# Expert products with longer moving sides, and splits three units ahead

## What was changed

Stage D: one product takes both activation parts, 2 x 192 columns, under one load of the high weights, and a second one the high part under the low weights. The two halves land side by side in a bank; ScalarE copies one, VectorE adds the other, gelu follows a step later, and the multiplication with the gates a step after the result was at hand. Two pairs of banks alternate.

Stage UP: activations become the stationary side and 512 columns of weights the moving side. Each unit has ten products where it had 24. The 192 tokens' high parts and the last 64 columns' mates are packed in 384 columns (h0, both, l0), so that one product with `both` serves the high part of tokens 128 to 191 and the low part of the same 64 at once; the halves are added at the end with a selection matrix (SEL). The results lie token-major in all eight banks, both halves of the width at a time, so the activations of a k-tile are split once and not twice.

Splits of weights are issued three units ahead up to stage D, four from there on; before, four throughout. The buffers of the gathered rows, the output and the tables move (SBUF addresses, not sizes), SPARSE0 delays the sparse work by eight steps, and the transposes of the result at the end fall away.

```diff
-NS, LA, NB = 6, 4, 3
-SPARSE0 = 36
+NS, LA, NB = 6, 3, 3
+SPARSE0 = 44
...
+def lead(u):
+
+    if u < U["D"]:
+        return (u + LA,)
+    return (u + LA, u + LA + 1) if u == U["D"] else (u + LA + 1,)
+
+
...
-def up_stage(tasks, need, unit, ev):
+def up_stage(tasks, need, unit):
 
     for v in range(256):
-        need(v)
-        unit(U["UP"] + v, v)
-        ev(v)
+        if v % 2 == 0:
+            need(v // 2)
+        unit(U["UP"] + v, v // 2, v % 2)
         tasks.tick()
...
-            ahf, alf = sb("ahf", 4096, at=ph), sb("alf", 4096, at=ph)
-            ah3 = ahf[:, :].rearrange("p (k t) -> p k t", k=16)
-            al3 = alf[:, :].rearrange("p (k t) -> p k t", k=16)
-        AHt, ALt = sb("ah", 4096, FR), sb("al", 4096, FR)
-        AH = AHt[:, :].rearrange("p (k t) -> p k t", k=16)
-        AL = ALt[:, :].rearrange("p (k t) -> p k t", k=16)
+            aaf = sb("aaf", 8192, at=ph)
+        aa = sb("aa", 8192, FR)
+        AA = aa[:, :].rearrange("p (s k t) -> p s k t", s=2, k=16)
+        AH, AL = AA[:, 0], AA[:, 1]
+        ah3, al3 = [aaf[:, i * 4096:(i + 1) * 4096].rearrange("p (k t) -> p k t", k=16) for i in range(2)]
...
-        B = [ctx.enter_context(nc.psum_tensor(f"b{i}", [128, 512], F32))[:, :] for i in range(8)]
+        psum = ctx.enter_context(nc.psum_tensor("b", [128, 4096], F32))
+        B = [psum[:, i * 512:(i + 1) * 512] for i in range(8)]
+        BP2 = [psum[:, i * 1024:(i + 1) * 1024].rearrange("p (a w) -> p a w", a=2) for i in range(4)]
 
...
-            ASH = [asb[:, i * ND:(i + 1) * ND] for i in range(4)]
-            ASL = [asb[:, (4 + i) * ND:(5 + i) * ND] for i in range(4)]
-            GE = [a.rearrange("p (a t) -> p a t", a=2) for a in (onet[:, 0:2 * ND], ex5[:, 512:512 + 2 * ND])]
-            SEL = ex5[:, 512 + 2 * ND:512 + 2 * ND + 64]
+
+            AS = [asb[:, i * 2 * ND:(i + 1) * 2 * ND] for i in range(4)]
+            GE = [a.rearrange("p (a t) -> p a t", a=2) for a in (onet[:, 0:2 * ND], ex5[:, 768:768 + 2 * ND])]
...
+            GBU = [aaf[:, i * 2048:(i + 1) * 2048] for i in range(2)]
+            ACC = aaf[:, 4096:6144]
...
-               + two(dn, 0, 128) + by_cols(up, 0, 128))
+               + two(dn, 0, 128) + two(up, 0, 128))
...
-            e.wait_ge(s_dot, 128)
+            e.wait_ge(s_u, U["UP"])
+            e.wait_ge(s_agv, 48)
+            e.tensor_tensor(SEL, ident[:, 0:64], ident[:, 64:128], ALU.add).then_inc(s_sel, 1)
...
-                hi(u + LA)
+                for n in lead(u):
+                    hi(n)
 
...
-                tc, n = exper.tokens, i // 2 % 2
-                bv = B[i // 2 % 4][:, 0:2 * ND].rearrange("p (a t) -> p a t", a=2)
+                p = i // 2
                 e.wait_ge(s_u, u)
+                if p >= 2:
+                    e.wait_ge(s_gl, exper.gelu_of[p - 2])
+                    e.wait_ge(s_gm, exper.product_of[p - 2])
+                cp(GE[p % 2], BP2[p % 2][:, :, ND:2 * ND]).then_inc(s_half, 1)
+                tasks.add(gelu(i))
+
+            def gelu(i):
+                yield
+                tc, g = exper.tokens, GE[i // 2 % 2]
+                e.wait_ge(s_sum, i // 2 + 1)
                 if tc:
-                    if exper.product[n]:
-                        e.wait_ge(s_gm, exper.product[n])
-                    act(GE[n][:, :, 0:tc], bv[:, :, 0:tc], ACT.Gelu).then_inc(s_gl, 1)
+                    act(g[:, :, 0:tc], g[:, :, 0:tc], ACT.Gelu).then_inc(s_gl, 1)
                 if tc < ND:
                     assert (i + 2) * ND <= 128 * ND - 7808
                     e.wait_ge(s_sp, 8)
                     e.wait_ge(s_hs, 1)
-                    act(AG[:, i:i + 2, tc:ND], bv[:, :, tc:ND], ACT.Gelu).then_inc(s_gl, 1)
+                    act(AG[:, i:i + 2, tc:ND], g[:, :, tc:ND], ACT.Gelu).then_inc(s_gl, 1)
                 exper.tile(i)
 
             def split(upto):
                 for n in exper.ahead(upto):
-                    k = n % 128
                     if n == 0:
                         e.wait_ge(s_agv, 48)
-                    if n < 128:
-                        e.wait_ge(s_gm, exper.product_of[k // 2])
-                        e.wait_ge(s_gl, exper.gelu_of[k // 2])
+                    e.wait_ge(s_gm, exper.product_of[n // 2])
+                    e.wait_ge(s_gl, exper.gelu_of[n // 2])
                     if n >= 4:
-                        e.wait_ge(s_u, U["UP"] + n - 3)
-                    cp(ASH[n % 4], AG[:, k, :]).then_inc(s_ash, 1)
-
-            def up_done(c):
-
-                e.wait_ge(s_u, U["UP"] + 128 * (c + 1))
-                for b in range(4):
-                    k = 8 * c + 2 * b
-                    cp(OT[:, k:k + 2, :], B[4 - 4 * c + b][:, 0:2 * ND].rearrange("p (a t) -> p a t", a=2)).then_inc(s_ot, 1)
+                        e.wait_ge(s_u, U["UP"] + 2 * n - 6)
+                    cp(AS[n % 4][:, 0:ND], AG[:, n, :]).then_inc(s_ash, 1)
 
             def unit_dn(u, *_):
                 unit(u)
                 if u == U["UP"] - 1:
-                    split(3)
+                    split(2)
 
             tasks.add(job())
             tasks.add(sparse())
             fm_tiles(U["D"], 128, tasks, unit_dn, sink_dn)
-            up_stage(tasks, lambda v: split(v + 4), lambda u, v: unit(u),
-                     lambda v: up_done(0) if v == 128 + 1 else None)
+
...
-                lo(u + LA)
+                for n in lead(u):
+                    lo(n)
 
...
+            def multiplied():
+
+                p = len(exper.tokens_of) - 1
+                if p >= 0 and exper.tokens_of[p]:
+                    tc = exper.tokens_of[p]
+                    e.wait_ge(s_gl, exper.own_of[p])
+                    e.wait_ge(s_agv, tc // 4)
+                    a = AG[:, 2 * p:2 * p + 2, 0:tc]
+                    tt(a, a, GE[p % 2][:, :, 0:tc], ALU.mult).then_inc(s_gm, 1)
 
             def sink_dn(i, u):
-                tc, n = exper.tokens, i // 2 % 2
-                if tc:
-                    e.wait_ge(s_gl, exper.gelus + 1)
-                    e.wait_ge(s_agv, tc // 4)
-                    tt(AG[:, i:i + 2, 0:tc], AG[:, i:i + 2, 0:tc], GE[n][:, :, 0:tc], ALU.mult).then_inc(s_gm, 1)
+                p = i // 2
+                e.wait_ge(s_u, u)
+                e.wait_ge(s_half, p + 1)
+                tt(GE[p % 2], GE[p % 2], BP2[p % 2][:, :, 0:ND], ALU.add).then_inc(s_sum, 1)
+                tasks.add(product(i))
+
+            def product(i):
+                yield
+                multiplied()
                 exper.tile(i)
 
             def split(upto):
                 for n in exper.ahead(upto):
                     e.wait_ge(s_ash, n + 1)
-                    low(ASL[n % 4], AG[:, n % 128, :], ASH[n % 4]).then_inc(s_asl, 1)
-
...
             def unit_dn(u, *_):
                 unit(u)
                 if u == U["UP"] - 1:
-                    split(3)
+                    split(2)
 
             tasks.add(job())
             tasks.add(sparse())
             fm_tiles(U["D"], 128, tasks, unit_dn, sink_dn)
-            up_stage(tasks, lambda v: split(v + 4), lambda u, v: unit(u),
-                     lambda v: finish(0, 1) if v == 194 else finish(0, 0) if v == 252 else None)
+
...
-                    if p >= 4:
-                        e.wait_ge(s_gl, exper.gelu_of[p - 4])
+                    if p >= 2:
+                        e.wait_ge(s_sum, p - 1)
                     else:
-                        e.wait_ge(s_sc, 5 + p)
+                        e.wait_ge(s_sc, 6 + 2 * p)
                 w = weights(u)
+                b = B[(i + j) % 4]
                 for kk in range(8):
                     k = kh * 8 + kk
-                    last = mm3(B[p % 4][:, j * ND:(j + 1) * ND], [a[:, kk * 128:(kk + 1) * 128] for a in w],
-                               (AH[:, k, TS:256], AL[:, k, TS:256]), k == 0, k == 15)
+                    hi, lo = [a[:, kk * 128:(kk + 1) * 128] for a in w]
+
+                    def both(stop):
+                        return mm(b[:, 0:2 * ND], hi, AA[:, :, k, TS:256], k == 0, stop)
+
+                    if k < 15:
+                        both(False)
+                    last = mm(b[:, 0:ND], lo, AH[:, k, TS:256], False, False)
+                    if k == 15:
+                        last = both(True)
                 last.then_inc(s_u, 1)
 
-            def up_unit(u, v):
-
-                c, i = v // 128, v % 128
-                if v == 0:
+            def up_unit(u, i, c):
+
+                if u == U["UP"]:
                     e.wait_ge(s_agv, 48)
                     e.wait_ge(s_sc, 8)
                     e.wait_ge(k_v, 326)
-                e.wait_ge(s_asl, v + 1)
+                if u == U["UP"] + 1:
+                    e.wait_ge(s_sum, 64)
+                e.wait_ge(s_asl, i + 1)
                 w = weights(u)
-                for b in range(8):
-                    if i == 0 and c == 1 and b % 2 == 0:
-                        e.wait_ge(s_gl, exper.gelu_of[60 + b // 2])
```

(209 more changed lines are left out.)

19 lines of the change are left out of this document (8 added, 11 removed).

## The program it belongs to

```python
def block(args):                       # xb: tokens, idx: experts of a token, gb: gates
    xb, idx, gb = args
    u = expert_down[idx]
    act = jax.nn.gelu(jnp.einsum('thkd,td->thk', u, xb), approximate=False)
    vv = expert_up[idx]
    return jnp.einsum('thk,thkd->td', (gb * act).astype(vv.dtype), vv)
```

## Where the time went without the edit

| | |
|---|---|
| median of three runs | 3437.71 us (3431.23 to 3438.0) |
| the profiled execution | 3434.61 us, its span 3432.8 us |
| TensorE busy, of the span | 3312.4 us, 96%, 25354 products |
| VectorE | 2221.7 us, 65% |
| ScalarE | 1683.4 us, 49% |
| GpSimd | 405.8 us, 12% |
| DMA moved | 727.89 MB, mean 212 GB/s |
| chain that ended last | TensorE 87%, VectorE 7%, DMA 3%, ScalarE 3% |

### Its profile

The page is one execution under the profiler, slowest core; times in us unless marked ns, Lnnn a source line. Parts: engine busy times, 40 slices in busy tenths (PEclk is TensorE's granted clock), DMA queues, the critical chain, the costliest instruction groups (busy, mean ns, idle before and its releaser), DMA issues.

```text
span 3432.8 us, 59136 instructions
## 1 busy us (share of the span) xinstructions
PE 3312.4 (96%) x25354; PEld 3165.2 (92%) x25354; DVE 2221.7 (65%) x3270; ACT 1683.4 (49%) x2557; POOL 405.8 (12%) x260
## 2 busy tenths in 40 slices
PE   7999989999999989899998998999999999999999
PEld 6999879999998878798977998999999999999999
DVE  4465555565564445566455599777776777787785
ACT  5454454444443444544444444788544444444444
POOL 1000000000000000000000041222222233223220
PEclk9999999999999999999999998999999999999999
DMA  5543345555555555453435555777888889899895
GB/s 184 186 148 120 131 143 175 182 184 184 184 183 193 195 170 171 150 170 113 134 129 189 174 190 191 250 252 253 274 293 295 279 287 332 320 330 331 309 331 172
DMA packets 189525, 727.89 MB, mean 212 GB/s; under 512 B 21056, under 2 KB 21184, under 8 KB 180048
## 3 DMA queue, kind: packets, MB, share of 16 engines
q1 hardware_dynamic: 160848, 585.44, 50.6%
q0 software_dynamic: 28048, 136.92, 11.7%
q10 hardware_dynamic: 368, 1.75, 0.2%
HBM read 719.24 MB, written 4.19 MB: 211 GB/s over the span
## 4 chain that ended last, share of the span: by engine, by line
PE 87%; DVE 7%; DMA 3%; ACT 3%; issue 1%; ACTq 0%; DVEq 0%
PE b L1843 86%; DVE wlo L1128 2%; DMA raw<-in_up 1%; DVE ar L1117 1%; DMA raw<-in_wo 1%; ACT whi L554 1%; PE b L1851 1%; ACT ar L550 0%; DVE ar L1640 0%; DVE ar L1643 0%; DVE ar L1649 0%; DVE ar L1125 0%; DVE al L1125 0%; DVE ar L1637 0%; DVE ar L1646 0%
## 5 line engine op out<-in xcount | busy, mean ns | idle before, releaser
L1128 DVE TENSOR_TENSOR wlo<-raw,whi 128x1024 fp32r<-128x1024 f32 x1091 | 1335.6, 1227 | 1107.1 <-ACT whi L554 1105.2
L554 ACT ACTIVATE whi<-raw 128x1024 fp32r<-128x1024 f32 x1104 | 1164.3, 1057 | 1389.8 <-DMA raw<-in_up 350.3
L1843 PE MATMUL b<-ah,whi 128*128 128x256 f32 (+1 forms) x4896 | 1385.3, 283 | 15.5 <-DVE wlo L1128 15.0
L1843 PE MATMUL b<-al,whi 128*128 128x256 f32 (+1 forms) x4896 | 1374.7, 281 | 0.0
L1843 PE MATMUL b<-ah,wlo 128*128 128x256 f32 (+1 forms) x4896 | 1374.2, 281 | 0.0
L1843 PEld LDWEIGHTS b<-ah,whi 128*128 128x128 f32 x4896 | 948.1, 194 | 20.2 <-DVE wlo L1128 11.7
L1843 PEld LDWEIGHTS b<-al,whi 128*128 128x128 f32 x4896 | 948.3, 194 | 0.1
L1843 PEld LDWEIGHTS b<-ah,wlo 128*128 128x128 f32 x4896 | 947.6, 194 | 0.0
L1843 PE MATMUL b<-asb,whi 128*128 128x192 f32 x4096 | 691.3, 275 | 10.3 <-DVE asb L1128 10.1
L1843 PEld LDWEIGHTS b<-asb,whi 128*128 128x128 f32 x4096 | 625.0, 193 | 11.7 <-DVE asb L1128 8.6
L1843 PE MATMUL b<-asb,wlo 128*128 128x192 f32 x2048 | 563.0, 275 | 0.0
(11 more groups left out here) (161 smaller groups left out, 2582.6 us busy)
## 6 DMA issues: line engine op xcount, KB each, us to landing
raw<-in_dn SPq DMA_DIRECT2D x256, 512.0 KB, 4.9
raw<-in_up SPq DMA_DIRECT2D x256, 512.0 KB, 6.1
raw<-in_wgu SPq DMA_DIRECT2D x176, 512.0 KB, 4.6
raw<-in_wdn SPq DMA_DIRECT2D x88, 512.0 KB, 4.5
raw<-in_w1fm SPq DMA_DIRECT2D x74, 512.0 KB, 4.2
raw<-in_w2fm SPq DMA_DIRECT2D x74, 512.0 KB, 3.7
raw<-in_wo SPq DMA_DIRECT2D x64, 512.0 KB, 3.7
raw<-in_w1v SPq DMA_DIRECT2D x32, 512.0 KB, 3.9
```

Of the source, the lines that this page charges most:

```text
L554: return e.activation(o, i, ACT.Copy)
L1128: return e.tensor_tensor(o, a, high.bitcast(F32), ALU.subtract)
L1843: return e.matmul(o, l, r, start=start, stop=stop)
```

## Timing with the edit

Faster: a run takes 4.8% less time than it did.

The kernel after takes 3269.85 us (3267.55 to 3273.48), against 3435.73 us of the kernel before in the same comparison: a ratio of 0.952, 95% interval 0.9503 to 0.9536, faster by 166 us. The profiled execution's span is 3265.8 us.

What follows compares the result with a forecast made beforehand. TensorE was taken to set the pace in both product stages: 104 and 111 us of products, less 15 for routing, 5 for ScalarE and VectorE and 37 for DMA, gave 158 us; likeliest 3280 us, range 3225 to 3340.

Steps and rivals of the forecast that it cites:

- A line of 0.41 ns a column: Both product stages: 256- and 512-column products lie on a line of 0.41 ns a column, so 384 columns cost about 172.
- short products that cost nearly what a 256-column one costs: Both product stages, on TensorE: a 192-column product takes 111.4 ns, a 256-column one 119.3.
- The routing takes 15 us of stage D's gain: Start of the first expert stage: VectorE is 98% held by routing, so some 50 units gain little, about 15 us.
- The gates behind it cost 5 us: Later in the first stage: ScalarE and VectorE reach 2.1 to 2.2 us a unit with added work, about 5 us lost.
- ScalarE's 82%: Later in the first stage: ScalarE's busy share, taken of 2673 ns a unit.
- The DMA's ceiling of 359 GB/s takes 37 us in UP: Second stage: full DMA gives some 359 GB/s, 2.43 us a unit over 192 units, so 37 us are lost.
- The shorter lead of the splits counts for nothing: Before the expert stages: the shorter lead of the splits was taken as nothing.
- The sum: Whole kernel: 215 - 15 - 5 - 37 = 158 us gained, kept as 160 less a few for hand-offs.
- The slower case, a chain of copy, addition and gelu at 2.9 us a unit: First stage: TensorE waits, +58 us, while the second gains nothing at 327 GB/s: about 3495 us; slower 0.04.

## Afterwards

### Why the prediction was right

The change made the kernel 166 us faster, 3269.85 us where 3280 was forecast in a range of 3225 to 3340. The main cause is fewer and longer products: in the kernel before, a 192-column product, with its load of the stationary side, cost 111.4 ns, though a 256-column one cost only 119.3 and a 512-column one 223.9. Taking the combined product of stage D apart again, and nothing else, put 71 us back (3341.1 us); cutting UP's 512-column products into 192 and 320 put 47 us back (3317.18 us). Every product of these kernels has a load of its own (898 of each from 2500 to 2600 us of the kernel before), so no run shows whether the floor of 111 ns is the load or another cost of each product; where the expectation of the cut into two calls it the price of a load, that is its author's reading.

Point by point:

- *A line of 0.41 ns a column, and short products that cost nearly what a 256-column one costs.* Right. The pair of 384 and 192 columns was forecast at 283 ns and took 287 (284 with the gathers left out, 705 products in 100 us); 192 and 320 columns took 258 ns where the line gives 257.
- *The routing takes 15 us of stage D's gain.* Too small: it was taken for some 50 units that gain little. Until 2140 us a unit of D took 3.35 us before (62 transfers, 1931.4 to 2135.5 us) and 3.43 after (69, 1906.3 to 2139.3), with VectorE 99% busy from 2000 to 2100 us: 69 units gained nothing, 69 x 0.41 = 28 us.
- *The gates behind it cost 5 us.* They cost about 2: from the 69th to the 165th transfer D took 297 us before and 259 after, 37 us of 96 x 0.41 = 39. But one reading was wrong: ScalarE's 82% was taken as a share of 2673 ns. The same row holds 128 products that fill the gate matrix, so a unit lasted about 3.1 us there and ScalarE's work was 2.5 us a unit, more than the forecast pace of 2.27. The kernel after has those products too, a unit there lasted 2.7 us, and ScalarE at 96% just fitted; that no more was lost is luck. Stage D gave 69 us where 84 were forecast.
- *The DMA's ceiling of 359 GB/s takes 37 us in UP.* The size was close, the reason wrong. Of 111 us UP gave 69, so 42 were lost. But with VectorE's sparse arithmetic cut to 64 columns the DMA moved 381 GB/s and UP came down by 26 us with the same traffic; without the gathers it came down by 36 us with VectorE's work the same. The step that failed is the scaling of 327 GB/s at a busy share of 0.91 to a ceiling of 359: 6% more was moved, 381, and UP was not held by it. What held UP was low parts that came late: weights or gathered rows landed late, and VectorE, 86% busy and in program order, had a sparse accumulation of 2.35 us to do before the low part that TensorE waited for, in 16 of its 17 waits from 2850 to 3200 us; these waits, 15.0 us, fell to 3.0 and 1.5 us in the two runs.
- *The shorter lead of the splits counts for nothing.* Wrong, and the largest miss. With the lead changed alone in the kernel before, it took 3410.32 us, 0.993 of before, and stage D began 23.7 us earlier with D and UP as long as ever. With a lead of four, ScalarE waited in program order for weights that had not landed while evictions and normalisation stood behind; from 370 to 490 us it waited 47.4 us for weights, with a lead of three 16.5.
- *The sum.* 104 + 111 us of products, less 28 for routing, some 7 for the gates and the rest of D (what is left over), and 42 in UP, plus 25 of the lead and 4 at the end, is 167. The forecast's 158 had 57 us of losses where 77 came, and left out the 25: two misses that nearly cancel, so the hit is better than its terms.
- *The slower case, a chain of copy, addition and gelu at 2.9 us a unit.* It did not come: where gates are applied, from 2200 to 2300 us, ScalarE was 96% busy and TensorE still 99.95%. With the new chain but short products D took 780 us, as before (775).

### What to carry to other kernels

Where short products cost nearly as much as longer ones, the lever is fewer and longer products: read the price from counts over time at two lengths, and make the moving side longer, even for some columns more (a unit of UP moves 10 x 512 columns where it moved 24 x 192). After that, list every engine's time per unit against the new pace, since the gain can end at the next one (UP gave 69 of 111 us), and take the length of a unit from the row itself, with all the products in it. An engine at 86% in program order was a limit here when its inputs came late. And a lookahead was not free on an engine that works in program order: one unit less of it gave 23.5 us here, 3410.32 against 3433.8, and ScalarE, with side work behind its splits, waited less for weights (16.5 us where it was 47.4, from 370 to 490 us). A lead shorter than three was not run, and the expert stages kept four.

### What the runs showed of the hardware

With UP's products cut into pieces of 192, 192 and 128 columns, the rows given with that run show TensorE idle for 7.1 us of the 10 from 2625 to 2635 us, the start of the stage, and the granted clock at 1.00 before, 0.91 and 0.50 in those two stretches. It read 0.50 from 3000 to 4200 us, with TensorE shown 100% busy, and still from 4250 to 4260 us; over the last 21 us it was 0.66. In the kernel after, TensorE idled for 6.7 us at the same place, from 2620 to 2635 us; the clock read 0.74 and 0.58 there, and 512-column products followed at 1.00:

```profile
core 0: us, PE busy (x) PEld busy (x) DVE busy (x) ACT busy (x) POOL busy (x), PEclk, DMA share, GB/s
2620.00:2625.00 5.00, 4.41 (x30) 3.92 (x28) 4.99 (x6) 3.11 (x4) 1.68 (x1) 1.00 1.03 389
2625.00:2630.00 5.00, 0.00 (x0) 0.00 (x0) 4.69 (x8) 3.62 (x7) 1.07 (x2) 0.74 0.90 335
2630.00:2635.00 5.00, 3.86 (x11) 3.10 (x12) 5.00 (x13) 1.72 (x3) 1.79 (x2) 0.58 0.37 111
2635.00:2640.00 5.00, 5.00 (x24) 4.12 (x23) 1.24 (x3) 0.70 (x1) 0.58 (x1) 1.00 0.73 233
```

Short products alone did not keep the clock down. The kernel before has a hole of its own in UP, 6.2 us idle from 3175 to 3185 us; the clock read 0.70 and 0.62 from 3180 to 3190 us, and 192-column products followed at 1.00:

```profile
3175.00:3180.00 5.00, 2.77 (x25) 2.59 (x24) 0.00 (x0) 0.94 (x1) 0.00 (x0) 1.00 1.02 419
3180.00:3185.00 5.00, 1.04 (x5) 1.05 (x6) 4.86 (x5) 5.00 (x9) 1.10 (x1) 0.70 0.66 265
3185.00:3190.00 5.00, 5.00 (x30) 5.00 (x30) 5.00 (x6) 0.93 (x3) 0.85 (x1) 0.62 0.61 210
3190.00:3195.00 5.00, 5.00 (x47) 5.00 (x47) 4.08 (x7) 2.31 (x4) 3.62 (x1) 1.00 0.72 220
```

The pieces of 192 and 320 columns came back too, from 0.59 between 2630 and 2635 us over 0.73 to 1.00 from 2640 us on. The clock of 0.50 in the cut into three was seen in one execution; why it did not come back there no run shows.

The price of a short product did not go by its columns between 128 and 192: from 2200 to 2300 us the kernel before did 128 products of 128 columns and 770 of 192, 898 in all, as many as from 2500 to 2600 us with 192 columns alone, 111 ns each. It was another at a lower clock: at 0.50, products of 192 and 128 columns took 213 ns on average (5627 in 1200 us).
